# Other units for 64 experts, two of them begun with a pair known only after ranking, and result rows read between the last weights

## The edit

The units are 37: one EVEN pair, two single experts, three turns of (MIXED, EVEN) four times and WHOLE, two EVEN pairs, five single experts. Only two experts (0 and 1) are set ahead of the ranking, at places 2 and 3; the first pair is taken from the ranked order, and its weights are asked for once the ranking is there. x (the residual) is turned into token rows behind the first unit's gate product, in banks 5 and 6, instead of ahead of all units. Expert 63 uses buffer 0 instead of 3, and the result rows of j = 0 to 4 are asked for one step at a time between the last weights and behind the units that free their places; j = 5 still comes last. VectorE now takes a unit's results at once from the last six units on, instead of the last three. Counts that semaphores are waited for follow.

```diff
-FIXED, TURNS, ENDS = 4, 6, 2
+HEAD, FIXED, TURNS, EVENS, ENDS = 2, 2, 3, 4, 5
 WHOLE, MIXED, EVEN = (P,), (P - P // 4, P // 4), (P // 2, P // 2)
 UNITS, first = [], 0
-for widths in [WHOLE] * FIXED + [MIXED, EVEN, MIXED, EVEN, WHOLE] * TURNS + [EVEN, WHOLE] * ENDS:
+for widths in [EVEN] + [WHOLE] * FIXED + ([MIXED, EVEN] * 4 + [WHOLE]) * TURNS + [EVEN] * 2 + [WHOLE] * ENDS:
     UNITS.append((first, widths))
     first += len(widths)
 assert first == EXPERTS
-TURN_EXPERTS = 9
+TURN_EXPERTS = 17
 YROWS = 8 * T
-SOON = len(UNITS) - 3
+LAST = len(UNITS) - 1
+SOON = LAST - 5
...
+def buffer_of(q):
+
+    return 0 if q == EXPERTS - 1 else q % 4
...
     w = min(widths)
-    return [((first + e) % 4, at + c, w) for e, at in enumerate(starts(widths)) for c in range(0, widths[e], w)]
+    return [(buffer_of(first + e), at + c, w) for e, at in enumerate(starts(widths)) for c in range(0, widths[e], w)]
...
-        exw = [bring[:, 0:6144], two[:, 0:6144], bring[:, 6144:12288], ysq[:, 0:6144]]
+        exw = [bring[:, 6144:12288], ysq[:, 0:6144], bring[:, 0:6144], two[:, 0:6144]]
...
-        Y_AT = (((0, 0), (0, 2)), ((0, 4), (1, 0)), ((1, 2), (2, 0)), ((2, 2), (1, 4)), ((2, 4), (3, 0)), ((3, 2), (3, 4)))
+        Y_AT = (((3, 0), (3, 2)), ((3, 4), (1, 0)), ((1, 2), (1, 4)), ((2, 0), (2, 2)), ((2, 4), (0, 0)), ((0, 2), (0, 4)))
...
-            expert_in(0, bass.ds(0, 1), sems_of(0), slice(0, 3))
+            expert_in(HEAD, bass.ds(0, 1), sems_of(HEAD), slice(0, 3))
             sp.wait_ge(s("lin_prod"), 5 * KB)
             for k, n in ((0, "sh_w_gate_2"), (2048, "sh_w_up_2")):
                 sp.dma_start(sh_gu[:, k:k + 2048].rearrange("p (k n) -> p k n", k=KB),
                              a[n][0].rearrange("(k p) n -> p k n", p=P)).then_inc(s("sh_loaded"), 16)
-            for q in range(1, 3):
-                expert_in(q, bass.ds(q, 1), sems_of(q), slice(0, 3))
+            expert_in(HEAD + 1, bass.ds(1, 1), sems_of(HEAD + 1), slice(0, 3))
             for k in range(2):
                 for half in range(2):
                     sp.dma_start(sh_dn[k][half], a["sh_w_down_2"][0][k * P:(k + 1) * P, half * 512:(half + 1) * 512])\
                         .then_inc(s(f"up{k}_loaded"), 16)
+            def expert_at(q):
+                return bass.ds(sp.value_load(order_tab[0:1, q:q + 1], min_val=0, max_val=EXPERTS - 1), 1)
+
+            sp.wait_ge(s("rt_step"), 5)
+            head = [expert_at(q) for q in range(HEAD)]
+            expert_in(0, head[0], sems_of(0), slice(0, 3))
             sp.wait_ge(s("front_stored"), 48)
-            expert_in(3, bass.ds(3, 1), sems_of(3), GU)
+            expert_in(1, head[1], sems_of(1), GU)
             sp.wait_ge(s("rt_step"), 8)
-            expert_in(3, bass.ds(3, 1), sems_of(3), DN)
+            expert_in(1, head[1], sems_of(1), DN)
 
             waiting = ()
-            for u, (first, widths) in enumerate(UNITS):
+            for u, (first, widths) in enumerate(UNITS[:LAST - 3]):
                 n = len(widths)
-                chosen = [(q, bass.ds(sp.value_load(order_tab[0:1, q:q + 1], min_val=0, max_val=EXPERTS - 1), 1))
-                          for q in range(first + 4, first + 4 + n) if q < EXPERTS]
+                chosen = [(q, expert_at(q)) for q in range(first + 4, first + 4 + n) if q < EXPERTS - 1]
                 for q, e in chosen:
                     sp.wait_ge(s("exp_gu"), u + 1)
                     expert_in(q % 4, e, sems_of(q), GU)
@@ -627,6 +637,7 @@
                     sp.wait_ge(s("exp_down"), 2 * u)
                     expert_in(q % 4, e, sems_of(q), DN)
                 waiting = chosen
+            assert not waiting
 
             def overflow_loads(q, n0):
...
-            last = len(UNITS) - 1
-            sp.wait_ge(s("exp_gu"), last - 1)
-            sp.wait_ge(s("y0_stored"), 16 * (last // 2))
-            sp.wait_ge(s("y1_stored"), 16 * (last // 2 - 1))
+            def stored(u):
+                for v in (u - 1, u):
+                    sp.wait_ge(s(f"y{v % 2}_stored"), 16 * (v // 2 + 1))
+
+            sp.wait_ge(s("exp_gu"), LAST - 3)
+            stored(LAST - 5)
             results_in(0, 0, Y_SEMS[0][0])
             results_in(0, 1, Y_SEMS[0][1])
-            sp.wait_ge(s("exp_down"), 2 * last - 2)
+            end = expert_at(EXPERTS - 1)
+            sp.wait_ge(s("exp_gu"), LAST - 2)
+            expert_in(buffer_of(EXPERTS - 1), end, sems_of(EXPERTS - 1), GU)
+            sp.wait_ge(s("exp_down"), 2 * (LAST - 3))
+            stored(LAST - 4)
             results_in(1, 0, Y_SEMS[1][0])
-            sp.wait_ge(s("exp_gu"), last)
+            sp.wait_ge(s("exp_down"), 2 * (LAST - 2))
+            expert_in(buffer_of(EXPERTS - 1), end, sems_of(EXPERTS - 1), DN)
+            sp.wait_ge(s("exp_gu"), LAST - 1)
             results_in(1, 1, Y_SEMS[1][1])
-            sp.wait_ge(s("y1_stored"), 16 * (last // 2))
+            stored(LAST - 3)
             results_in(2, 0, Y_SEMS[2][0])
+            sp.wait_ge(s("exp_down"), 2 * (LAST - 1))
             results_in(2, 1, Y_SEMS[2][1])
-            sp.wait_ge(s("exp_down"), 2 * last)
-            sp.wait_ge(s("y0_stored"), 16 * (last // 2 + 1))
+            sp.wait_ge(s("exp_gu"), LAST)
+            stored(LAST - 2)
             results_in(3, 0, Y_SEMS[3][0])
             results_in(3, 1, Y_SEMS[3][1])
+            sp.wait_ge(s("exp_down"), 2 * LAST)
+            stored(LAST - 1)
             results_in(4, 0, Y_SEMS[4][0])
-            sp.wait_ge(s("exp_gu"), last + 1)
+            sp.wait_ge(s("exp_gu"), LAST + 1)
             results_in(4, 1, Y_SEMS[4][1])
 
             def overflow_moved():
...
-            sp.wait_ge(s("y1_stored"), 16 * (last // 2 + 1))
+            stored(LAST)
             results_in(5, 0, Y_SEMS[5][0])
             results_in(5, 1, Y_SEMS[5][1])
             for t in range(TT):
...
-            table(rank_at[:, 0:FIXED], [[1, FIXED]], 0, 0)
-            END = FIXED + TURN_EXPERTS * TURNS
+            table(rank_at[:, HEAD:HEAD + FIXED], [[1, FIXED]], 0, 0)
+            START = HEAD + FIXED
+            END = START + TURN_EXPERTS * TURNS
 
             def turns_of(x):
-                turns = x[:, FIXED:END].rearrange("p (i c) -> p i c", c=TURN_EXPERTS)
-                return turns[:, :, 0:8].rearrange("p i (h c) -> p i h c", c=4), turns[:, :, 8], \
-                    x[:, END:].rearrange("p (i c) -> p i c", c=3)
-
-            inner, alone, ends = turns_of(rank_at)
+                turns = x[:, START:END].rearrange("p (i c) -> p i c", c=TURN_EXPERTS)
+                return turns[:, :, 0:16].rearrange("p i (h c) -> p i h c", c=4), turns[:, :, 16], \
+                    x[:, END:END + EVENS], x[:, END + EVENS:]
+
+            inner, alone, evens, ends = turns_of(rank_at)
             mixed = FIXED + TURNS + ENDS
-            even = mixed + 2 * TURNS
-            light = even + 4 * TURNS + 2 * ENDS
+            even = mixed + 4 * TURNS
+            light = even + 8 * TURNS + EVENS + HEAD
             table(alone, [[1, TURNS]], FIXED, 0)
-            table(ends[:, :, 2], [[1, ENDS]], FIXED + TURNS, 0)
-            table(inner[:, :, :, 0], [[2, TURNS], [1, 2]], mixed, 0)
-            table(inner[:, :, :, 1], [[2, TURNS], [1, 2]], light, 0)
-            table(inner[:, :, :, 2], [[4, TURNS], [2, 2]], even, 0)
-            table(inner[:, :, :, 3], [[4, TURNS], [2, 2]], even + 1, 0)
-            table(ends[:, :, 0:2], [[2, ENDS], [1, 2]], even + 4 * TURNS, 0)
+            table(ends, [[1, ENDS]], FIXED + TURNS, 0)
+            table(inner[:, :, :, 0], [[4, TURNS], [1, 4]], mixed, 0)
+            table(inner[:, :, :, 1], [[4, TURNS], [1, 4]], light, 0)
+            table(inner[:, :, :, 2], [[8, TURNS], [2, 4]], even, 0)
+            table(inner[:, :, :, 3], [[8, TURNS], [2, 4]], even + 1, 0)
+            table(evens, [[1, EVENS]], even + 8 * TURNS, 0)
+            table(rank_at[:, 0:HEAD], [[1, HEAD]], even + 8 * TURNS + EVENS, 0)
             pool.memset(cap_at, float(P)).then_inc(s("moe_consts"), 1)
...
-            for m in range(2 * TT):
-                t, half = divmod(m, 2)
-                pe.wait_ge(s("tokens_taken"), 2 * TT + m)
-                for b in range(4):
-                    tr = pe.transpose(ps[2 + m % 2][:, b * P:(b + 1) * P], xT[:, 4 * half + b, t * P:(t + 1) * P], ident[:])
-                tr.then_inc(s("tokens_turned"), 1)
+            def turn_residual():
+
+                pe.wait_ge(s("rt_step"), 8)
+                for m in range(2 * TT):
+                    t, half = divmod(m, 2)
+                    wait(pe, s("tokens_taken"), 2 * TT + m if m > 1 else 0)
+                    for b in range(4):
+                        tr = pe.transpose(ps[5 + m % 2][:, b * P:(b + 1) * P], xT[:, 4 * half + b, t * P:(t + 1) * P], ident[:])
+                    tr.then_inc(s("tokens_turned"), 1)
+
             pe.wait_ge(s("overflow_known"), 1)
             turn_rows(0, 0)
-            pe.wait_ge(s("tokens_taken"), 4 * TT + 1)
```

(37 more changed lines are left out.)

## The computation

```
scores = sigmoid(hf @ router_w)
_, idx = top_k(where(emask, scores + router_bias, -inf), 6)        # of the 4 best of 8 groups
wts = take_along_axis(scores, idx); wts = wts / sum(wts) * 2.5
for each expert e, its tokens tok:
    y = (silu(h[tok] @ w_gate[e]) * (h[tok] @ w_up[e])) @ w_down[e] * w[:, None]
x = x + g2 * (segment_sum(y, tok) + swiglu(hf, sw_gate, sw_up, sw_down))
return rms_norm(x, final_g)
# w_gate, w_up: (64, 1024, 256), w_down: (64, 256, 1024)
```

## Where the time went without the edit

| | |
|---|---|
| median of 3 runs | 2575.64 us (2570.58 to 2576.49) |
| the profiled execution's own time | 2576.88 us |
| its span | 2574.9 us |
| TensorE matmul busy | 2390.2 us, 93% |
| VectorE busy | 1260.0 us, 49% |
| ScalarE / GpSimd busy | 647.3 us, 25% / 723.0 us, 28% |
| bytes moved by DMA | 404.94 MB, mean 157 GB/s |
| hardware DMA queue q1 | 366.18 MB, 40.4% of 16 engines |

### One profiled run, no edit

How to read it: one execution, slowest core, us unless ns; L and a number is a source line. 1 busy time by engine, 2 the same in 40 slices (tenths; PEclk the granted TensorE clock), 3 DMA queues, 4 the chain that set the end, 5 groups by cost and what they waited for, 6 DMA issues and landing times. The chain is left out here.

```text
span 2574.9 us, 36591 instructions
## 1 busy us (share of the span) xinstructions
PE 2390.2 (93%) x13399; PEld 1530.6 (59%) x13399; DVE 1260.0 (49%) x2740; ACT 647.3 (25%) x1299; POOL 723.0 (28%) x749
## 2 busy tenths in 40 slices
PE   8999999989999999999989989999899988987894
PEld 7546888877666548888874544555555433332331
DVE  1026877897423236666973333666633322322226
ACT  2214344311333221211013553333122111110111
POOL 3016778764000014544552100111121111111110
PEclk9999999999999999999989999999989989998997
DMA  4225555441212133233213211111144999999997
GB/s 148 69 79 166 145 163 163 143 123 54 66 50 58 50 88 92 81 86 98 90 54 91 74 35 38 29 29 34 43 180 171 350 418 418 412 407 395 396 411 297
DMA packets 268496, 404.94 MB, mean 157 GB/s; under 512 B 13218, under 2 KB 230008, under 8 KB 243776
## 3 DMA queue, kind: packets, MB, share of 16 engines
q1 hardware_dynamic: 253120, 366.18, 40.4%
q0 software_dynamic: 13904, 34.43, 4.0%
q10 hardware_dynamic: 1328, 2.38, 0.2%
HBM read 393.05 MB, written 24.56 MB: 162 GB/s over the span
## 5 line engine op out<-in xcount | busy, mean ns | idle before, releaser
L1860 PE MATMUL bank<-bring 128*32 128x512 f32 (+2 forms) x704 | 242.6, 625 | 18.2 <-issue 17.2
L1114 PE MATMUL bank<-ysq 128*128 128x256 f32 x960 | 214.5, 380 | 0.0
L1114 PEld LDWEIGHTS bank<-ysq 128*128 128x128 f32 x960 | 183.4, 191 | 24.8
L773 POOL TENSOR_TENSOR ysq<-ysq 128x512 f32<-128x512 f32 x23 | 29.4, 1276 | 486.8 <-ACT ysq L1955 430.0
L3055 DVE TENSOR_TENSOR xT<-bank,xT 128x128 f32<-128x128 f32 x76 | 18.7, 286 | 270.7 <-ACT xT L2356 270.6
L1114 PE MATMUL bank<-hT,bring 128*128 128x256 f32 x640 | 146.5, 383 | 3.0 <-issue 3.0
L1860 PE MATMUL bank<-ysq,bring 128*64 128x512 f32 (+2 forms) x320 | 128.0, 645 | 17.2 <-issue 17.2
L1875 PE MATMUL bank<-bring,xT 128*32 128x512 f32 (+2 forms) x352 | 128.8, 635 | 9.8 <-DMA ysq<-exp_w_down 7.2
L1114 PEld LDWEIGHTS bank<-hT,bring 128*128 128x128 f32 x640 | 122.9, 192 | 20.5 <-issue 3.8
L782 POOL TENSOR_TENSOR two<-two 128x1024 f32<-128x1024 f32 (+2 forms) x72 | 120.2, 1670 | 45.7 <-ACT two L1975 24.8
L1860 PEld LDWEIGHTS bank<-bring 128*32 128x32 f32 (+2 forms) x704 | 73.2, 135 | 96.8 <-issue 96.2
(11 more groups left out here) (579 smaller groups left out, 4992.0 us busy)
## 6 DMA issues: line engine op xcount, KB each, us to landing
bring<-f_w_in SPq DMA_DIRECT2D x88, 512.0 KB, 5.1
bring<-exp_w_gate SPq DMA_DIRECT2D x32, 1024.0 KB, 13.7
bring<-exp_w_up SPq DMA_DIRECT2D x32, 1024.0 KB, 20.7
bring<-exp_w_down SPq DMA_DIRECT2D x32, 1024.0 KB, 23.7
two<-ada_w SPq DMA_DIRECT2D x24, 1024.0 KB, 5.2
bring<-f_w_down SPq DMA_DIRECT2D x40, 512.0 KB, 3.5
two<-exp_w_gate SPq DMA_DIRECT2D x16, 1024.0 KB, 13.9
two<-exp_w_up SPq DMA_DIRECT2D x16, 1024.0 KB, 21.7
```

The lines of the kernel that those rows point to most:

```text
L1114: mm = pe.matmul(ps[bank][:, 256 * half:256 * half + 256], weights[:, k, :], rhs[:, k, :], start=(k == 0), stop=(k == 3))
L1860: mm = pe.matmul(ps[3][at:at + m, :].rearrange("p (m n) -> p m n", m=2), hgT[par][:, k, at:at + m], w, start=(k == 0), stop=(k == KB - 1))
```

## Expected

DMA queues carrying expert weights set the pace from about 2030 us, then a tail of TensorE, one scatter and VectorE sums. Of 12 to 13 us gained, about 8 are given back, net 4 to 5: 2570 us, range 2560 to 2580.

## Timing with the edit

Change in run time: +0.3%.

| | before | after |
|---|---|---|
| median | 2571.24 us (14 runs, 2566.44 to 2576.49) | 2580.5 us (14 runs, 2572.7 to 2584.75) |
| ratio | | 1.003, 95% interval 1.002 to 1.0039 |
| the profiled execution | 2576.88 us, span 2574.9 | 2577.55 us, span 2575.4 |
| TensorE matmul busy | 2390.2 us | 2375.5 us |
| bytes moved by DMA | 404.94 MB | 404.94 MB |

The kernel became slower by 0.3%, about 8 us by the ratio (9 us between these two medians), where 5 us less had been forecast. The two profiled executions differ by only 0.5 us in span, because one of before is slow for its kernel and the one of after fast; so the stage is measured from one instruction that both have, the first turning of the residual or of gathered rows, right behind the shared expert's gate products.

What follows compares the result with a forecast made beforehand.

Steps and rivals of the forecast that it cites:

- the closing units give 8 us back: Closing stretch: TensorE-bound single units give back about 8 of the 12 to 13 us gained, net 4 to 5 us.
- The start, forecast 9.7 us: Kernel start: without the residual in front, experts 4 and 5 begin near 2011 instead of 2020.7; weights saturate queues 9.7 us earlier.
- The middle, forecast 3 us: Turns bound by the weight queues: three single units inside them instead of six save perhaps 3 us.
- the two even pairs should have their down weights near 2472: Before the closing singles: the down weights of the last two even pairs are there near 2472 us.
- the next unit's down product end 19 us behind those weights (2491): Unit 32, behind the last pair: it also waits for its down weights and ends near 2491 us.
- The forecast's own other side: Closing stretch: last pair's weights land ten microseconds later, behind queued gate weights, and five singles follow serially: about 2584 us.
- slower by over 0.3%: Whole kernel: the outcome of being slower by more than 0.3%, given a chance of 0.16.
- Five singles at 12.6 us each: Closing units: TensorE sets the end; after unit 32 near 2491, four more at 12.6 us end near 2541, against 2545.2.
- Result reads, forecast to bring little: End of the kernel: VectorE sums hold the sequel, so result rows loaded earlier bring little.
- The sequel behind the last down product: To the end of the span: 29.7 us, held by VectorE sums, stays, perhaps less 0.5 us.

## Afterwards

### Why the prediction was wrong

The forecast was 2570 us, 5 us less than the time then known; measured was a ratio of 1.003, about 8 us more. It let the start gain 12 to 13 us together with the middle and the closing units give 8 us back. Measured from the first turning of rows behind the shared expert's gate products (the mark below), the start gained 10.2 us and 17.5 us were lost behind it.

**The main cause.** Down weights came late, and the change made TensorE need them at once. With the start changed alone the kernel took 2563.85 us against 2573.4, ratio 0.9969; with everything changed 1.003. Of the 0.61% (16 us) between the two, 0.35% (9 us) is one line of the diff: in the last six units instead of the last three, a unit's down product comes right behind its own gate product. Put back to three, the otherwise changed kernel had ratio 0.9995 (0.9985 to 1.0005). In the changed kernel TensorE stood still for 8.1 us (2469.4 to 2477.5) for the down weights of the last pair, experts 57 and 58, and the product behind the wait ran at the lower clock at first (granted clock 0.50 from 2477.5 to 2482.6), so that it took 6.3 us instead of 3.7. With the later down product these weights landed as late, 514.4 us behind the mark against 515.6, but TensorE made the gate product of expert 59 meanwhile and had no such wait.

**The start, forecast 9.7 us, right.** The unit with experts 4 and 5 began 42.0 us behind the mark instead of 52.2, 10.2 us earlier; with the start alone the end came earlier by the same 10.2 us in the profile and by 0.31%, 8 us, in the timed runs.

**The middle, forecast 3 us, not seen at the end.** From 49 to 489 us behind the mark the weight queue moved 160.19 MB in the changed kernel and 158.65 MB in the one with the start alone, which has six singles in its turns. At the changed kernel's mean rate there, 160.19 MB in 440 us, the 1.54 MB are 4.2 us. So nothing was lost in the middle, but no run shows that this lead in bytes became time: the gate product of expert 60 began 519.2 us behind the mark with the later down product, and 518.7 us with the start alone.

**The wrong step: "the two even pairs should have their down weights near 2472".** The forecast had the down weights of the last two pairs landed there. Those of the last pair landed at 2477.2, in an execution whose mark lay 6.8 us earlier than in the one reckoned from: 12 us late. The forecast does not show how it came to 2472; it has one rate, 8.7 us for an expert, and no term for how long a request is under way. By the order of requests 165.7 MB, 52.7 experts, stood from 2010.9 us on up to the end of these weights, and at the measured 362 GB/s they would have been there at 2469. When they landed the queue had moved 168.7 MB, 3.0 MB of later requests among them: that is 8 of the 12 us, and the other 4 lie in the sum. A landing 25.6 us after the request was nothing special; from 2050 us on the median was 25. From there on the forecast was right in size: it had the next unit's down product end 19 us behind those weights (2491) and four singles follow, and measured were 19.2 us and 12.45 us for each single, so the 12 us arrived at the end undiminished. That next unit did not wait for weights as forecast; they had landed 2.8 us before TensorE began it. The forecast never mentions that more down products now come at once, and its closing units all have this order; that edit is what let a late weight stop TensorE.

**The forecast's own other side came close.** It gave 2584 us for the case that the last pair's weights land ten microseconds late because the gate weights of the next experts go ahead of them, and that all five singles follow serially, and held "slower by over 0.3%" for 0.16. The lateness (12 us), the serial singles and nearly the time (median 2580.5) came out so. But asking in another order did not mend it: with the last pair's down weights asked for ahead of 4 MB of gate weights, a wait of 9.4 us came one unit later, and the ratio was 1.0041.

**Not a hit: the kernel with the later down product.** Its 2570.66 us look like the 2570 forecast, but the kernel before took 2573.4 us beside it, so its ratio of 0.9995 is no gain that these runs can tell, where 5 us (0.2%) had been forecast.

**Five singles at 12.6 us each, right in size.** They followed every 12.45 us. That they are bound by TensorE is only half right: with half of their gate and up products left out (17.5 us of work) the kernel gained 7 to 9 us (ratio 1.0002), and with the later down product as well about 7 us (0.9967 against 0.9995). The last 0.26% (7 us) between the kernel with the later down product and the one with the start alone lie in the last four experts: both begin expert 60 at the same time (519.2 and 518.7 us behind the mark), and to the end of the last down product it is 55.0 us in four units against 47.3 us in three. This fits units that need more TensorE time (11.7 us) than queue time (8.7 us an expert), but where the singles stand was not changed by itself, so this share is located, and its cause inferred, not shown.

**Result reads, forecast to bring little, right.** With the first three moved behind the last weights the ratio was 1.0025 instead of 1.003. The sequel behind the last down product was 29.3 us against 29.7: VectorE's sums run through it.

### What to carry to other kernels

Where weights arrive just in time, keep one independent product between asking for a result and using it: here weights as late then caused no wait, and the one reordering of requests that was tried did not replace that. In a forecast of when weights are there, count the time a request is under way beside the bytes ahead of it. Measure a change of the start by itself before judging the end. And read every changed constant for what it reorders: here one number, not the new units, made the larger part of the loss.

### What the runs showed of the hardware

**Where the clock falls moves the same code by microseconds.** Ahead of the changed stage TensorE runs short matmuls with gaps, and the granted clock falls for a while. Between the request of the shared expert's weights and the first turning it was 59.8 us in the profile before (1908.68 to 1968.44) and 56.4 us after (1905.24 to 1961.61), but 60.2 us (1898.68 to 1958.86) in the changed kernel with the later down product and 56.4 us in the one with the start alone, which run the same code up to there, so it is not the change. The table by stretch, before and then after, from 1910 and from 1907 us on (PEclk is the third column from the right):

```profile
1910.00:1920.00 10.00, 10.00 (x64) 10.00 (x64) 0.18 (x1) 3.56 (x7) 4.59 (x34) 0.68 1.03 366
1920.00:1930.00 10.00, 7.54 (x26) 5.77 (x25) 5.42 (x36) 4.25 (x7) 2.01 (x2) 0.50 1.01 422
```

```profile
1907.00:1917.00 10.00, 10.00 (x77) 10.00 (x77) 0.18 (x1) 3.71 (x7) 3.93 (x36) 0.83 1.04 378
1917.00:1927.00 10.00, 7.53 (x18) 3.59 (x18) 9.10 (x51) 5.87 (x9) 4.97 (x4) 0.83 0.62 243
```

Busy time is the same, 17.5 us in each pair of rows, and more was done in it after, 95 matmuls against 90. The Trainium skill, page "TensorE: Matmul & The Clock Gate", section "What's actually happening", says that half speed is the default and activity lifts it; the matmuls of 1.09 and 1.06 us behind the 8.1 us wait, at a granted clock of 0.50, and of 0.59 us further on, at 0.99, agree.

**A transfer can land well after its share of bytes has gone by.** The last pair's down weights landed 25.6 us after their request, when 3.0 MB of later requests had moved already. The Trainium skill, page "DMA: Bandwidth & Descriptors", section "Why a DMA increments its semaphore by 16 and not by 1", says that one transfer runs on up to 16 engines that finish independently and that its semaphore counts them all, which would allow it; no view here tells the engines apart, so no run shows that this was the reason.
